# A two-layer diffusion trunk: modulation tiles moved out of the first mixer, range sums in two rounded passes

## What was changed

- The 96 tiles of both layers are divided as 28 in the first stage, 12 in the first norm, 8 in the second norm and 48 in the first expert stage. The mixer makes none. The new class ModBatch loads the tiles of a norm in two or three transfers and multiplies them: after the sums of squares in the first norm, one behind each block's transposes in the second.
- The first stage turns no expert rows; the mixer turns 64 units instead of 60, with a thirteenth unit in each head at the end of its backward pass.
- The log gates are split into a rounded part (ScalarE writes it as fp32r) and the rest (VectorE subtracts). A range sum is two fp32r matmuls, one for each part, into the same PSUM, in place of one float32 matmul. GpSimd makes fp32r copies of the tables once.
- The tables of the mixer are loaded after the tiles of the first norm and have a semaphore of their own.

```diff
+MOD_TILES = (28, 12, 8, 48)
...
+class ModBatch:
...
+    def load(self, sp):
+        for n, end in enumerate(self.ends):
+            some = slice(self.ends[n - 1] if n else 0, end)
+            sp.dma_start(self.w[:, some].rearrange("p m c n -> p m (c n)"),
+                         self.B.a["w_mod"][self.at][some].rearrange("m p c n -> p m (c n)")).then_inc(self.landed[n], 16)
+
+    def multiply(self, pe, m):
+        if m == 0 or m in self.ends:
+            pe.wait_ge(self.landed[self.ends.index(m) + 1 if m else 0], 16)
+        for c in range(C):
+            mm = pe.matmul(self.out[:, m, :], self.w[:, m, c, :], self.B.cond[:, c, :], start=c == 0, stop=c == C - 1)
+        if m == self.count - 1:
+            mm.then_inc(self.summed, 1)
...
 def modulation(B):
-    SIZES = (1, 1, 2, 4, 4, 4)
+    SIZES, N = (1, 1, 2, 4, 8, 12), MOD_TILES[0]
...
-        turner.begin(sp)
-        for n in range(turner.count):
-            turner.follow(sp, n)
-        turner.land(sp)
...
-        for m in range(2 * C):
+        for m in range(N):
...
 def norm(B, layer, gain, shift, scale, segs, split=0, ahead=(), tiles=None):
...
+        if mod and not split:
+            for m in range(mod.count):
+                mod.multiply(pe, m)
         if split:
             for c in range(C):
                 pe.wait_ge(shifted, c + 1)
...
                 mm.then_inc(row_mm, 1)
+                if mod:
+                    mod.multiply(pe, c)
...
 def gla(B, project_ahead):
...
+            def part_sums(to, d, c, cols):
+                here = slice((d * CHUNKS + c) * P, (d * CHUNKS + c + 1) * P)
+                for n, part in enumerate((la_high, la_low)):
+                    mm = pe.matmul(to, part[par][:, here], sums_r[d][:, cols], start=n == 0, stop=n == 1)
+                return mm
...
             def level_sums(c):
-                left, right = la[par][:, c * P:c * P + P], la[par][:, (CHUNKS + c) * P:(CHUNKS + c + 1) * P]
-                pe.matmul(ps[:, 0, :], left, sums[0][:, 0:512], start=True, stop=True)
-                pe.matmul(ps[:, 1, :], left, sums[0][:, 512:1024], start=True, stop=True)
-                pe.matmul(ps[:, 2, 0:P], left, sums[0][:, 1024:1152], start=True, stop=True)
-                pe.matmul(ps[:, 2, P:512], right, sums[1][:, 0:384], start=True, stop=True)
-                pe.matmul(ps[:, 3, :], right, sums[1][:, 384:896], start=True, stop=True).then_inc(ex_mm, 1)
-
-            pe.wait_ge(la_ok, NZ * h + NZ)
+                part_sums(ps[:, 0, :], 0, c, slice(0, 512))
+                part_sums(ps[:, 1, :], 0, c, slice(512, 1024))
+                part_sums(ps[:, 2, 0:P], 0, c, slice(1024, 1152))
+                part_sums(ps[:, 2, P:512], 1, c, slice(0, 384))
+                part_sums(ps[:, 3, :], 1, c, slice(384, 896)).then_inc(ex_mm, 1)
+
+            pe.wait_ge(split, NZ * h + NZ)
...
-                for m in BESIDE[s]:
-                    mod.multiply(pe, MOD * h + m, m % 2, m)
...
+        def round_gates(h, par, u):
+            some = half_chunks(UNITS[u][1])
+            act.wait_ge(la_ok, place(h, u))
+            act.copy(la_high[par][:, some], la[par][:, some]).then_inc(rounded, 1)
...
+        def split_gates(h, par, u):
+            some = half_chunks(UNITS[u][1])
+            dve.wait_ge(rounded, place(h, u))
+            dve.tensor_tensor(la_low[par][:, some], la[par][:, some], la_high[par][:, some].bitcast(F32),
+                              ALU.subtract).then_inc(split, 1)
...
-            dve.wait_ge(mod.used, MOD * h + MOD + 2)
-            mod.add(dve, h, MOD)
+            turner.turn(dve, BEFORE + UNITS_OF_HEAD * h + CHUNKS)
```

More of the change, by code:

```diff
@@ L54 @@
 TURN_UNITS = 2 * KEYS // QUAD
-TURN_MOD, TURN_GLA, TURN_ATT, TURN_OUT = 4, 12, 4, (16, 12)
+TURN_GLA, TURN_ATT, TURN_OUT = 12, 4, (16, 12)
 OUT_SLOTS = 4
@@ L59 @@
 PART_ARENA = 4 * D
+MIXER_AHEAD = 24704
+GATES_AT, GATE_PARTS = 14336, 2 * (LEVELS + 2) * P + 8 * CHUNKS * P
 KEYS_AHEAD = 2 * C * P + 2 * P
@@ L192, in build @@
         B.ones = sb("ones", P)
+        with nc.sbuf_tensor("ahead_of_gates", [P, GATES_AT], F32):
+            with nc.sbuf_tensor("gate_parts", [P, GATE_PARTS], F32R) as whole:
+                B.gate_parts = whole
         with nc.sbuf_tensor("mixer_arena", [P, MIXER_ARENA], F32) as whole:
@@ L217, in build @@
         stages = [make(modulation)]
+        first = [sum(MOD_TILES[:n]) for n in range(4)]
         for layer, segs in ((0, (CTX, LAT)), (1, (LAT,))):
@@ L221, in build @@
             keys = make(product_keys, layer, segs)
-            stages += [make(norm, layer, B.gains[:, layer], 0, 1, (CTX, LAT), 0, mixer["ahead"]),
+            stages += [make(norm, layer, B.gains[:, layer], 0, 1, (CTX, LAT), 0, mixer["ahead"],
+                            (first[1], MOD_TILES[1]) if layer == 0 else None),
                        mixer, project,
-                       make(norm, layer, B.gains[:, 2 + layer], 3, 4, segs, SPARSE_TILES[layer], keys["ahead"]),
+                       make(norm, layer, B.gains[:, 2 + layer], 3, 4, segs, SPARSE_TILES[layer], keys["ahead"],
+                            (first[2], MOD_TILES[2]) if layer == 0 else None),
                        keys, make(peer, layer, segs)]
@@ L327, in add, with __init__ @@
                           self.B.mod_bias[:, at].unsqueeze(2).to_broadcast([P, tiles, 2]), ALU.add).then_inc(self.added, 1)
+class ModBatch:
+    def __init__(self, B, ar, first, count):
+        self.B, self.count = B, count
+        self.at = slice(first, first + count)
+        self.w = ar.take(count * C * P).rearrange("p (m c n) -> p m c n", m=count, c=C)
+        self.out = B.ps[:, 7, 0:2 * count].rearrange("p (m s) -> p m s", s=2)
+        self.ends = (2, 6, count)
+        self.landed, self.summed = [B.sem(f"tile_in{n}") for n in range(len(self.ends))], B.sem("summed")
+    def load(self, sp):
[10 more added lines that the diff above has]
+            mm.then_inc(self.summed, 1)
+    def add(self, dve):
+        dve.wait_ge(self.summed, 1)
+        dve.tensor_tensor(self.B.mod.rearrange("p l k c s -> p (l k c) s")[:, self.at, :], self.out,
+                          self.B.mod_bias[:, self.at].unsqueeze(2).to_broadcast([P, self.count, 2]), ALU.add)
 class RowTurner:
@@ L389, in modulation @@
     raw = ar.take(C * 2).rearrange("p (c s) -> p c s", s=2)
-    w = ar.take(2 * C * C * P).rearrange("p (m c n) -> p m c n", m=2 * C, c=C)
-    out = B.ps[:, 0, 0:4 * C].rearrange("p (m s) -> p m s", s=2)
+    w = ar.take(N * C * P).rearrange("p (m c n) -> p m c n", m=N, c=C)
+    out = B.ps[:, 0, 0:2 * N].rearrange("p (m s) -> p m s", s=2)
     cond_in, cond_ready, start_in, summed = (B.sem(x) for x in ("cond_in", "cond_ready", "start_in", "summed"))
     w_in = [B.sem(f"tile_in{n}") for n in range(len(SIZES))]
-    turner = RowTurner(B, 0, 0, TURN_MOD, [ar.take(2 * D) for _ in range(2)], [ar.take(D) for _ in range(4)])
     def sync(sp):
@@ L424, in vector, with norm @@
     def vector(dve):
-        for n in range(turner.count):
-            turner.turn(dve, n)
         dve.wait_ge(cond_in, 32)
         dve.wait_ge(summed, 1)
-        dve.tensor_tensor(B.mod.rearrange("p l k c s -> p (l k c) s")[:, 0:2 * C, :], out,
-                          B.mod_bias[:, 0:2 * C].unsqueeze(2).to_broadcast([P, 2 * C, 2]), ALU.add)
+        dve.tensor_tensor(B.mod.rearrange("p l k c s -> p (l k c) s")[:, 0:N, :], out,
+                          B.mod_bias[:, 0:N].unsqueeze(2).to_broadcast([P, N, 2]), ALU.add)
     return {"sync": sync, "tensor": tensor, "scalar": scalar, "vector": vector}
-def norm(B, layer, gain, shift, scale, segs, split=0, ahead=None):
+def norm(B, layer, gain, shift, scale, segs, split=0, ahead=(), tiles=None):
     dst = B.x
@@ L446, in norm @@
     factor = ar.take(C * 2).rearrange("p (c s) -> p c s", s=2)
+    if not split:
+        ar.at = MIXER_AHEAD
+    mod = ModBatch(B, ar, *tiles) if tiles else None
     used, squared, root, chain_s, scaled, shifted, high, low, row_mm, row_ev = (
@@ L513, in vector @@
                 ins.then_inc(row_ev, 1)
+        if mod:
+            mod.add(dve)
     def refined_reciprocal(dve, chain, r, ms, tmp):
@@ L524, in sync @@
     def sync(sp):
-        if ahead:
-            ahead(sp)
+        for load in ahead[:1]:
+            load(sp)
+        if mod:
+            mod.load(sp)
+        for load in ahead[1:]:
+            load(sp)
     return {"sync": sync, "scalar": scalar, "tensor": tensor, "vector": vector}
@@ L545, in gla @@
     walpha = ar.take(2 * 512).rearrange("p (d n) -> p d n", d=2)
+    assert ar.at == GATES_AT
     sums = [ar.take((LEVELS + 2) * P) for _ in range(2)]
+    la = [ar.take(2 * CHUNKS * P) for _ in range(2)]
+    parts = Arena(B.gate_parts)
+    sums_r = [parts.take((LEVELS + 2) * P) for _ in range(2)]
+    la_low, la_high = ([parts.take(2 * CHUNKS * P) for _ in range(2)] for _ in range(2))
+    ar.at += 4 * CHUNKS * P
     masks = ar.take(NMASK * P)
@@ L549, in gla @@
```

(95 more changed lines are left out.)

## The computation

```python
for i in range(DEPTH):
    mod_l = split_cols(cond_lat @ w_mod[i] + b_mod[i], (D_MODEL,) * 6)
    mod_c = split_cols(cond_ctx @ w_mod[i] + b_mod[i], (D_MODEL,) * 6)
    a_lat = modulate(rmsnorm(h_lat, norm1_g[i]), mod_l[0], mod_l[1])
    ...
# in the gated linear attention, per head and direction:
z = lo @ w_alpha[d] + b_alpha[d]
log_a = log_sigmoid(z) / GLA_TAU
b = cumsum(log_a)                 # within a chunk
decay = exp(b[i] - b[j])          # masked
scores = sum(q[i] * k[j] * decay)
s = exp(b_last) * s + (k * exp(b_last - b)).T @ v
```

## The kernel as it stood

| what | value |
|---|---|
| median of 3 runs | 5116.07 us (5114.26 to 5117.12) |
| the profiled execution's own time, its span | 5112.4 us, 5110.6 us |
| TensorE, VectorE busy | 85%, 67% of the span |
| first stage | 0 to 62 us: TensorE busy 54.74 us, transfers at 311 GB/s |
| first norm | 62 to 100 us: TensorE busy 13.41 us, the last of it at 79.3 us |
| first mixer | 100 to about 852 us |
| 300 to 430 us (inside the mixer) | TensorE busy 122.60, VectorE 78.22 of 130 us, transfers at 223 GB/s |

### One profiled run, no edit

One profiled execution on the slowest core, in us unless ns is written; L12 is line 12 of the kernel. 1 busy time (PEld: TensorE's weight loads), 2 busy tenths in 40 slices (PEclk: granted clock), 3 DMA queues, 4 the chain that ended last, 5 costly groups with the idle time before them and its releaser, 6 DMA issues. The chain is left out here.

```text
span 5110.6 us, 54755 instructions
## 1 busy us (share of the span) xinstructions
PE 4353.6 (85%) x18847; PEld 2969.2 (58%) x18847; DVE 3399.7 (67%) x7418; ACT 1214.6 (24%) x2191; POOL 1823.0 (36%) x1652
## 2 busy tenths in 40 slices
PE   7899986693888799999999977886747778999997
PEld 5577664382555566667666644552533435666765
DVE  2366665578878777776777745664687775666665
ACT  2222311110444311111111122331213332222221
POOL 0022111022766555554555500000237774344331
PEclk9899978797999999999999989997878989999998
DMA  6967775612999999999999927667338999999995
GB/s 231 312 184 218 206 212 160 211 45 80 367 376 364 356 372 352 360 360 342 369 354 361 358 92 226 173 187 222 119 102 330 351 341 351 356 356 359 357 357 192
DMA packets 514328, 1407.98 MB, mean 276 GB/s; under 512 B 45693, under 2 KB 128637, under 8 KB 509215
## 3 DMA queue, kind: packets, MB, share of 16 engines
q1 hardware_dynamic: 329758, 733.60, 44.1%
q0 software_dynamic: 184320, 671.17, 34.6%
HBM read 1226.33 MB, written 178.26 MB: 275 GB/s over the span
## 5 line engine op out<-in xcount | busy, mean ns | idle before, releaser
L1723 POOL DMA_INDIRECT expert_rows<-u_rows,peer_arena x640 | 885.1, 1383 | 1274.5 <-DVE expert_rows L2025 1035.9
L1768 PE MATMUL ps<-part_arena,peer_part_arena 128*128 128x384 f32 (+1 forms) x4096 | 1035.4, 335 | 29.8 <-DVE peer_part_arena L2068 27.9
L2025 DVE SCALAR_TENSOR_TENSOR expert_rows<-expert_rows,mixer_in 128x1024 f32<-128x1024 f32 x640 | 761.7, 1223 | 139.2 <-DMA expert_rows<-u_rows,peer_arena 127.2
L1730 POOL DMA_INDIRECT expert_rows<-in_peer_v,peer_arena x640 | 730.6, 1142 | 196.0 <-issue 182.8
L1740 PE MATMUL ps<-expert_rows,peer_arena 128*128 128x512 f32 x1024 | 530.4, 669 | 294.8 <-DVE peer_arena L2033 284.4
L1768 PEld LDWEIGHTS ps<-part_arena,peer_part_arena 128*128 128x128 f32 x4096 | 699.0, 190 | 92.7 <-issue 77.9
L1777 PE MATMUL ps<-best,peer_arena 128*128 128x512 f32 x1540 | 685.3, 592 | 0.0
L1768 PE MATMUL ps<-mixer_in_parts,peer_part_arena 128*128 128x384 f32 (+1 forms) x2048 | 633.2, 309 | 0.0
L1740 PEld LDWEIGHTS ps<-expert_rows,peer_arena 128*128 128x128 f32 x1024 | 209.1, 214 | 560.8 <-issue 307.8
L2052 DVE SCALAR_TENSOR_TENSOR peer_arena<-expert_rows,peer_arena 128x1024 f32<-128x1024 f32 x381 | 489.7, 1285 | 30.2 <-DVE peer_arena L2052 1.9
L1777 PEld LDWEIGHTS ps<-best,peer_arena 128*128 128x128 f32 x1540 | 285.0, 189 | 296.0 <-issue 296.0
(11 more groups left out here) (270 smaller groups left out, 6199.8 us busy)
## 6 DMA issues: line engine op xcount, KB each, us to landing
peer_arena<-in_peer_u SPq DMA_DIRECT2D x256, 512.0 KB
best<-in_peer_v SPq DMA_DIRECT2D x154, 512.0 KB
mixer_arena<-in_peer_u SPq DMA_DIRECT2D x272, 256.0 KB, 7.8
u_rows<-mixer_arena SPq DMA_DIRECT2D x136, 512.0 KB, 6.6
hidden<-in_peer_u SPq DMA_DIRECT2D x240, 256.0 KB, 6.3
u_rows<-hidden SPq DMA_DIRECT2D x120, 512.0 KB, 5.1
gates<-peer_arena SPq DMA_DIRECT2D x20, 2048.0 KB
peer_arena<-in_peer_v SPq DMA_DIRECT2D x52, 512.0 KB
```

Of the source, the lines that this page charges most:

```text
L1723: pool.indirect_dma_start(u_ring[:, k % U_SLOTS, :], None, u_table, bass.IndirectOffsetOnAxis(u_index[s][:, m:m + 1], 0)).then_inc(u_row_i ...
L1730: pool.indirect_dma_start(v_ring[:, k % V_SLOTS, :], None, v_table, bass.IndirectOffsetOnAxis(v_index[s][:, m:m + 1], 0)).then_inc(v_row_i ...
L1768: mm = pe.matmul(ps[:, 6, 0:dense_tok], left[j % len(left)][:, c, :], right[:, c, :], start=at == 0, stop=at == len(todo) - 1)
L2025: dve.scalar_tensor_tensor(out=rows, in0=rows, scalar=1.0, in1=B.x[:, :, rows_at + s * P:rows_at + s * P + P], op0=ALU.mult, op1=ALU.mult, ...
```

## On the chip

New time over old: 1.0034, so close to no change.

The changed kernel took 5132.73 us (median of 7 runs, 5130.19 to 5136.37) against 5115.52 us for the kernel before on the same chip: a ratio of 1.0034, 95% interval 1.0019 to 1.0049. It is slower by 17 us. The profiled spans differ by as much, 5128.4 against 5110.6 us.

The account below looks back on a forecast made before the run. TensorE was taken to bound the first stage, several engines in turn the mixer's chunks, TensorE's tiles and VectorE's turns its backward steps. About +60 us added and 68 us from the mixer gave -8 us: 5108 us, range 5060 to 5152.

Parts of the forecast that it names:

- The first stage grows by 12 x 3.4 = 40 us: First stage, bound by TensorE: 12 more tiles at 3.4 us each add 40 us, all on the path.
- Twelve tiles in the first norm leave some 12 us: First norm: twelve tiles cost 22 to 41 us; about 20 us of TensorE's idle time absorbs most, some 12 stay.
- Eight tiles in the second norm cost some 8 us: Second norm: eight tiles placed between its transposes add some 8 us.
- The range sums give 30 us, 1.3 us in each of 24 chunks: Mixer chunks: range sums fall from 3.45 us to 1.7 or 3.0; at 1.3 us less, 24 chunks give 30 us.
- The tiles' removal and the freed transfers give 38 us: Mixer: 32 tiles removed give 30 us (about 7 a head, 3 in the prelude), freed transfers a few microseconds more.
- The seventh turn: Mixer: a seventh row turn joins each backward pass; it may leave most of about 7 us a head gained.
- The other side: Store waits hold backward passes, norm tiles run at 3.4 us: mixer gives 30 us, other stages take 70, 5156 us; slower 0.36.

## Looking back

### Why the prediction was wrong

The prediction added about 60 us for tiles that move out of the mixer, took off 68 us for the mixer, and ended 8 us faster; the kernel became 17 us slower. The tiles added 71 us, 11 more than forecast, and the mixer gave 51, 17 less; the other stages gave 2.

- **Main cause of the outcome.** The 32 moved tiles run on the path at TensorE's half speed, most of them at 3.4 us. They lengthen the first stage and the two norms by 71.3 us (37.2, 19.4 and 14.7), and the mixer gives back only 51.1. With the same loads, and the tiles of these stages streamed as 512 columns so that TensorE came to full speed (1.73 us a tile in the first stage), the three stages lost 56.8 us and the kernel took 5082.7 us, under the 5113.2 us of the kernel before beside it. Some 34 of the 56.8 us belong to the moved tiles, by their share of the first stage's; their growth would then be some 38 us, less than the mixer's 51.1. That run leaves out the turning of the result rows into columns, so it prices the clock and is no finished kernel.
- **"The first stage grows by 12 x 3.4 = 40 us" held.** TensorE's work there grew by 41.0 us (54.74 to 95.70) and the stage by 37.2, because before the change the row turns' stores had kept it open to 64.8 us, 4.5 us behind TensorE's last tile. The 3.4 us is right, though 16 of 58 records in 12 us would make it 3.3: the whole stage before gives 54.74 us for 16 tiles, 3.42 each.
- **"Twelve tiles in the first norm leave some 12 us" was too low.** The price was taken between 1.84 us, the best tile of the mixer, and 3.4 us. Where TensorE ran tiles and nothing else its clock fell to 0.50 in the profile, so ten of the twelve went at 3.43 us. All twelve took 40.4 us with their one wait, 20.9 us of TensorE's time had been idle, and the stage grew by the difference, 19.4 us. The lower end of that range belonged to another neighbourhood: in the mixer the tile stood between wide products.
- **"Eight tiles in the second norm cost some 8 us" was too low.** TensorE sets the pace at 3.95 us a block, of which the tile takes 3.41 at the clock of 0.50 that it finds there, and the stage grew by 14.7 us. With the tiles streamed as 512 columns it still grew by 10.1.
- **"The range sums give 30 us, 1.3 us in each of 24 chunks" is the step that failed most.** The sums did get faster, from 3.61 to 2.54 us a chunk, 1.07 us. But with the float32 sums put back the mixer was only 11.4 us longer (kernel 5147.2 us). A later chunk got 0.4 to 0.9 us shorter in the second head (15.87 to 14.97 and 15.46 us), since VectorE, which had waited 1.77 us for the exponentials, then waited only 0.22 us and could not follow further. The chunks gave 16.6 us in all; in each head's first chunk VectorE's row turns end later than the sums' results, and the start of the mixer, where VectorE now waits for the split gates, became 6.6 us longer, which the prediction did not price.
- **"The tiles' removal and the freed transfers give 38 us" came out by luck.** With float32 sums the mixer was 39.7 us shorter than before, of the 88.5 us of tile work and waits that left TensorE. But this is a net of two terms. The row turns that joined the mixer cost it 19.5 us, so the tiles' leaving gave some 59 us, if the parts add; no run takes the tiles out alone.
- **The seventh turn was named and not priced.** It makes VectorE take up the first chunk 8.4 us after its decays are ready. With the four units turned in the first stage again, where transfers and VectorE are idle behind the tiles, that stage stayed at 102 us, the mixer became 19.5 us shorter and the kernel took 5113.4 us, level with the kernel before. Moving these turns cost 19 us that the change need not have had, as much as the whole loss.
- **The other side was described half rightly.** The forecast's counter-case had norm tiles at 3.4 us and 70 us of growth, and that came, with 71. It had the mixer give 30 us, since the waits for stores would hold the backward passes where they were; the mixer gave 51, and VectorE's waits for stores went from 108 to 89 us.

### What to carry to other kernels

Price moved TensorE work at the clock of the place it moves to: a tile of narrow matmuls that cost as little as 1.84 us amid the mixer's wide products cost 3.4 us on its own, one wide matmul beside each did not change that, and the way to have it cheap is to let the large operand stream. Before work is taken out of a stage, look which engine ends next there: 88 us less on TensorE gave 40 with four more row turns on VectorE, and by difference some 59 without them, since VectorE's turns and their stores ended nearly as late. And what fills a stage that is bound by another engine, like the turns behind the tiles, is free there and should be left.

### What the runs showed of the hardware

TensorE stayed at half speed through 95.7 us of unbroken tile matmuls (3.42 us a tile), and through 140 us in which one 512-column matmul stood between every two tiles (1.71 us each, against 0.86 us in the mixer); with 512-column matmuls alone it reached full speed in the same stage (1.73 us a tile). In the first norm the clock fell from 1.00 to 0.50 while the engine was busy without a gap and ran only tiles. With a wide matmul beside each tile it fell there too, again without idle time, and a tile went from 1.84 to 3.41 us.

In the first stage with a wide matmul beside each tile the profile showed 1.00 throughout, where the time of a 512-column matmul says half of it. The Trainium skill, "TensorE: Matmul & The Clock Gate", section "Seeing it yourself", warns that the clock's recorded events have been seen to be unreliable. This stage agrees, and a known matmul's duration is the better witness.
